# The first tile's first feed-forward on rows without the norm's root, with some first loads moved

### Which function is being tuned?

```python
def rmsnorm(x, g):
    y = xf * lax.rsqrt(jnp.mean(xf * xf, axis=-1, keepdims=True) + EPS)
    return (y * g.astype(jnp.float32)).astype(x.dtype)

def swiglu_ffn(x, w_gate, w_up, w_down):
    return (jax.nn.silu(x @ w_gate) * (x @ w_up)) @ w_down

def reference(...):      # x (8, 4096, 1024) float32, D_FF 2816
    x = x + 0.5 * swiglu_ffn(rmsnorm(x, ffn1_norm), ffn1_w_gate, ffn1_w_up, ffn1_w_down)
    x = x + hybrid_mixer(rmsnorm(x, mix_norm), ...)      # attention and pooling
    x = x + 0.5 * swiglu_ffn(rmsnorm(x, ffn2_norm), ffn2_w_gate, ffn2_w_up, ffn2_w_down)
    return rmsnorm(x, final_norm)
```

### What does the change do?

In the first tile's first feed-forward, `hT` holds x times the norm's weights only. The sum of squares is taken on TensorE after unit 0 instead of ahead of it, the root goes to `rr[:, 0]`, and for each of the 22 units VectorE multiplies the gate product by the root (into `uT`), ahead of Silu, and the up product by the root, ahead of `hid`. Units 1 to 7 are issued after the second quarter of x; the second tile of x after the seventh up product, the bias table and its two companions after the sixteenth, the third tile of x after the first tile's pooling. The squares and adds of the second tile's norm come two units later, and its sum one unit later.

```diff
             e.wait_ge(s_x0[3], 16)
+            e.wait_ge(p_up, 7)
             load_x(1)
+            e.wait_ge(p_up, 16)
             e.dma_start(out=invc[:]...)
             e.dma_start(out=etab[:]...)
             e.dma_start(out=far[:]...)
-            e.wait_ge(p_up, 12)
+            e.wait_ge(p_pool, 4)
             load_x(2)
...
                 if u == 1:
-                    e.wait_ge(s_x0[2], 16)
+                    e.wait_ge(s_x0[1], 16)
...
-                e.activation(out=acc[:, n % 2, :], in_=bank[sum_bank(i, n)], func=AF.Ln, scale=1.0 / D,
+                to = rr[:, 0, :] if (i, n) == (0, 0) else acc[:, n % 2, :]
+                e.activation(out=to, in_=bank[sum_bank(i, n)], func=AF.Ln, scale=1.0 / D,
                              bias=epsc[:, 0:1]).then_inc(a_rl, 1)
                 e.wait_ge(a_rl, R)
-                e.activation(out=acc[:, n % 2, :], in_=acc[:, n % 2, :], func=AF.Exp, scale=-0.5).then_inc(a_ri, 1)
+                e.activation(out=to, in_=to, func=AF.Exp, scale=-0.5).then_inc(a_ri, 1)
...
-                    e.wait_ge(p_gate, n + 1)
+                    if F == 0:
+                        e.wait_ge(v_gate, n + 1)
+                        gated = uT[:, j % 2, 16:16 + T]
+                    else:
+                        e.wait_ge(p_gate, n + 1)
+                        gated = bank[2 * (j % 3)]
...
-                    if following < NT and 11 <= j < 11 + NDC:
-                        if j == 11:
+                    at = 13 if F == 0 else 11
+                    if following < NT and at <= j < at + NDC:
+                        if j == at:
                             x_loaded(e, following)
-                        square(following, 0, j - 11)
+                        square(following, 0, j - at)
...
+            def hidden_first():
+                def scaled_gate(j):
+                    e.wait_ge(p_gate, j + 1)
+                    if j >= 2:
+                        e.wait_ge(a_silu, j - 1)
+                    e.tensor_tensor(out=uT[:, j % 2, 16:16 + T], in0=bank[2 * (j % 3)], in1=rr[:, 0, :],
+                                    op=ALU.mult).then_inc(v_gate, 1)
+                for j in range(NFC):
+                    if j == 0:
+                        e.wait_ge(a_ri, root_of(0, 0))
+                    scaled_gate(j)
+                    e.wait_ge(p_up, j + 1)
+                    up = uT[:, 2 + j % 2, 16:16 + T]
+                    link(e.tensor_tensor(out=up, in0=bank[2 * (j % 3) + 1], in1=rr[:, 0, :], op=ALU.mult))
+                    e.wait_ge(a_silu, j + 1)
+                    e.tensor_tensor(out=hid[:, j, :], in0=sg[:, j % 3, :], in1=up, op=ALU.mult).then_inc(v_hid, 1)
+                    if 14 <= j < 14 + NDC - 1:
+                        added(1, 0, j - 13)
...
-            for q in range(1, NDC):
-                added(0, 0, q)
             for q in range(NDC):
-                gained(0, 0, q)
-            hidden(0, 0, None, 1)
+                e.wait_ge(s_x0[q // 2], 16)
+                e.tensor_scalar(out=hT[:, 0, q, :], in0=xres[:, 0, q, :], scalar1=prm[:, G1 + q:G1 + q + 1], scalar2=None,
+                                op0=ALU.mult).then_inc(v_h, 1)
+                if q > 0:
+                    added(0, 0, q)
+            hidden_first()
...
-            summed(0, 0)
-            gate_up(0, 0, (1, 0), 20, none)
+            gate_up(0, 0, {0: (0, 0), 21: (1, 0)}, none)
```

More of the change, by code:

```diff
@@ L197, in build_program @@
         v_y = sem("dve_y")
+        v_gate = sem("dve_first_gate")
         block = E(nc.Block())
@@ L376, in gate @@
                     n = F * NFC + j
-                    e.wait_ge(p_gate, n + 1)
+                    if F == 0:
[4 more added lines that the diff above has]
+                        gated = bank[2 * (j % 3)]
                     if n >= 3:
                         e.wait_ge(v_hid, n - 2)
-                    e.activation(out=sg[:, n % 3, :], in_=bank[2 * (j % 3)], func=AF.Silu).then_inc(a_silu, 1)
-                    if following < NT and 11 <= j < 11 + NDC:
-                        if j == 11:
+                    e.activation(out=sg[:, n % 3, :], in_=gated, func=AF.Silu).then_inc(a_silu, 1)
+                    at = 13 if F == 0 else 11
+                    if following < NT and at <= j < at + NDC:
+                        if j == at:
                             x_loaded(e, following)
-                        square(following, 0, j - 11)
+                        square(following, 0, j - at)
             def project(i, early, late):
@@ L755, in summed, with gate_up @@
                 e.matmul(bank[sum_bank(i, n)], lhsT=ones, rhs=accb[:, n % 2, :], start=True, stop=True).then_inc(p_sum, 1)
-            def gate_up(i, f, hook, at, free):
+            def gate_up(i, f, hooks, free):
                 F = ffns.index((i, f))
@@ L783, in gate_up @@
                     ins.then_inc(p_up, 1)
-                    if hook is not None and j == at:
-                        summed(*hook)
+                    if j in hooks:
+                        summed(*hooks[j])
             def down(i, f, c, lo, hi, inside, free6, free7):
@@ L1003, in _ @@
             e.wait_ge(s_cb, 16)
-            summed(0, 0)
-            gate_up(0, 0, (1, 0), 20, none)
+            gate_up(0, 0, {0: (0, 0), 21: (1, 0)}, none)
             e.wait_ge(s_pw, 16)
             down(0, 0, -1, 0, 8, None, (), ((a_rl, root_of(1, 0)),))
-            gate_up(1, 0, (0, 1), 0, none)
+            gate_up(1, 0, {0: (0, 1)}, none)
             project(0, None, None, (held_hid(1, 0, 20),), (held_hid(1, 0, 22), (v_xf, 8), (a_rl, root_of(0, 1))))
@@ L1012, in _ @@
             project(1, (0, 2), None, ((v_xw, 6),), ((v_xw, 8),))
-            gate_up(0, 1, (2, 0), 20, (((a_ln, 16),), ((a_v, 6),), ((a_v, 8),)))
+            gate_up(0, 1, {20: (2, 0)}, (((a_ln, 16),), ((a_v, 6),), ((a_v, 8),)))
             down(0, 1, 1, 0, 8, None, ((a_pool, 8),), ((a_rl, root_of(2, 0)),))
@@ L1016, in _ @@
             for c in range(2, NT):
-                gate_up(c, 0, (c - 1, 2), 0, after_mix(c - 1))
+                gate_up(c, 0, {0: (c - 1, 2)}, after_mix(c - 1))
                 down(c, 0, -1, 0, 8, None, ((v_xw, 8 * c - 3),), ((a_rl, root_of(c - 1, 2)),))
-                gate_up(c - 1, 1, (c, 1), 0, none)
+                gate_up(c - 1, 1, {0: (c, 1)}, none)
                 project(c, None, (c + 1, 0) if c + 1 < NT else None, (held_hid(c - 1, 1, 20),),
@@ L1029, in _ @@
                     down(c - 1, 1, -1, HELD, 8, (HELD * NFC + 14, (c, 2)), ((v_xw, 8 * c + 5),), ((v_xw, 8 * c + 6),))
-            gate_up(NT - 1, 1, None, 0, after_mix(NT - 1))
+            gate_up(NT - 1, 1, {}, after_mix(NT - 1))
             summed(NT - 2, 3)
```

### What did one profiled run look like?

How to read it: one execution, slowest core, us unless ns; L and a number is a source line. 1 busy time by engine, 2 the same in 40 slices (tenths; PEclk the granted TensorE clock), 3 DMA queues, 4 the chain that set the end, 5 groups by cost and what they waited for, 6 DMA issues and landing times.

```text
span 2438.4 us, 35338 instructions; the slowest of 8 cores (2434.1 to 2438.4 us)
## 1 busy us (share of the span) xinstructions
PE 2337.4 (96%) x12122; PEld 1071.9 (44%) x12360; DVE 918.9 (38%) x1431; ACT 803.7 (33%) x1233; POOL 332.2 (14%) x630
## 2 busy tenths in 40 slices
PE   5999989999999999999999999999999999999997
PEld 2444444444444444444444444444444444444443
DVE  2232462452335513345134442344423444224523
ACT  2323442531245212452125421254212542125411
POOL 1111111111110111101111011110111111111110
PEclk9999999999999999999999999999999999999999
DMA  9999678689996899959999599985999869998496
GB/s 181 187 171 158 103 124 138 111 160 184 165 149 102 162 182 164 149 96 183 173 159 148 91 192 172 159 143 96 189 173 159 138 99 179 158 152 130 78 170 151
DMA packets 97083, 364.34 MB, mean 149 GB/s; under 512 B 11152, under 2 KB 11408, under 8 KB 95888
## 3 DMA queue, kind: packets, MB, share of 16 engines
q0 software_dynamic: 90144, 327.39, 83.3%
q1 hardware_dynamic: 6768, 34.66, 4.2%
HBM read 672.59 MB, written 16.78 MB: 283 GB/s over the span
## 4 chain that ended last, share of the span: by engine, by line
PE 85%; ACT 4%; DVE 4%; issue 3%; DMA 3%; another core or an unknown queue 0%; ACTq 0%; DVEq 0%; POOL 0%; SPq 0%; POOLq 0%
PE ps L778 24%; PE ps L781 24%; PE ps L859 23%; PE ps L901 3%; DMA wr<-w 2%; PE ps L813 2%; PE ps L836 2%; PE ps L919 1%; PE ps L991 1%; PE ps L967 1%; PE ps L840 1%; PE ps L975 1%; DVE ptmp L600 1%; DVE apT L611 1%; ACT expS L446 1%
## 5 line engine op out<-in xcount | busy, mean ns | idle before, releaser
L778 PE MATMUL ps<-hT,wr 128*128 128x512 bf16 x2754 | 665.6, 381 | 9.9 <-DMA wr<-w 3.6
L781 PE MATMUL ps<-hT,wr 128*128 128x512 bf16 x2766 | 662.9, 380 | 2.8
L859 PE MATMUL ps<-hid,wr 128*128 128x512 bf16 x2729 | 627.2, 380 | 9.8 <-issue 7.9
L335 POOL DMA_DIRECT2D wr<-w x624 | 330.8, 531 | 2065.2 <-PE ps L781 1031.2
L577 DVE TENSOR_TENSOR hid<-sg,ps 128x512 bf16<-128x512 f32 x352 | 241.9, 687 | 836.2 <-PE ps L781 791.4
L381 ACT ACTIVATE sg<-ps 128x512 f32<-128x512 f32 x352 | 208.6, 596 | 878.4 <-PE ps L778 860.1
L778 PEld LDWEIGHTS ps<-hT,wr 128*128 128x128 bf16 x2816 | 276.1, 98 | 344.3 <-issue 15.2
L781 PEld LDWEIGHTS ps<-hT,wr 128*128 128x128 bf16 x2816 | 276.2, 98 | 334.5 <-issue 4.2
L859 PEld LDWEIGHTS ps<-hid,wr 128*128 128x128 bf16 x2816 | 262.0, 98 | 323.9 <-issue 29.9
L360 ACT ACTIVATE sqr<-xres 128x512 f32<-128x512 f32 x224 | 139.7, 627 | 355.0 <-DVE xres L588 323.4
L588 DVE SCALAR_TENSOR_TENSOR xres<-ps,xres 128x512 f32<-128x512 f32 x128 | 87.9, 688 | 277.6 <-PE ps L859 276.8
(11 more groups left out here) (60 smaller groups left out, 1060.4 us busy)
## 6 DMA issues: line engine op xcount, KB each, us to landing
wr<-w POOLq DMA_DIRECT2D x624, 512.0 KB, 8.0
y<-xres SPq DMA_DIRECT2D x32, 512.0 KB, 12.8
xres<-x SPq DMA_DIRECT2D x7, 2048.0 KB, 16.0
xres<-x SPq DMA_DIRECT2D x4, 512.0 KB, 10.9
etab<-biasT SPq DMA_DIRECT2D x1, 1024.0 KB, 25.8
poolw_s<-poolw POOLq DMA_DIRECT2D x1, 128.0 KB, 35.6
cb_s<-cb POOLq DMA_DIRECT2D x1, 64.0 KB, 7.5
invc_s<-invc SPq DMA_DIRECT2D x1, 32.0 KB, 19.9
```

The source lines that it names most:

```text
L335: e.dma_start(out=wr[:, u % NW, :], in_=w_h[source(u)]).then_inc(s_w[u % NW], 16)
L778: ins = e.matmul(bank[b], lhsT=w[:, c, :], rhs=h[:, c, :], start=(c == 0), stop=(c == NDC - 1))
L781: ins = e.matmul(bank[b + 1], lhsT=w[:, NDC + c, :], rhs=h[:, c, :], start=(c == 0), stop=(c == NDC - 1))
L859: ins = e.matmul(bank[6 + d % 2], lhsT=blocks(unit_at["dn", i, f, t // 16])[:, t % 16, :], rhs=hid[:, fc, :], start=(fc == 0), stop=(fc == ...
```

### What were the times without the change?

| what | value |
|---|---|
| time, median of 3 (2437.61 to 2659.13) | 2438.94 us |
| the profiled execution: its time / its span | 2439.97 us / 2438.4 us (cores 2434.1 to 2438.4) |
| busy share TensorE / VectorE / ScalarE | 96% / 38% / 33% |
| weight unit (512 KB) from issue to landing, median | 8.0 us |
| a tile of x (2048 KB) from issue to landing, median | 16.0 us |

### What was predicted before the run?

Apart from its first 55 us the kernel was taken as TensorE-bound (96% busy); 6 us from the second unit's earlier start, 3.4 from a removed wait and 3 from clock summed to 12 us, predicting 2427 us, range 2420 to 2435.

### Did it help?

New time over old: 0.9951, so close to no change.

| what | before | after |
|---|---|---|
| time, median | 2440.53 us | 2428.12 us |
| ratio after to before, 95% interval | | 0.9951 [0.9939, 0.9964] |
| the profiled execution: its time / its span | 2439.97 / 2438.4 us | 2427.17 / 2425.6 us |
| spans of the eight cores | 2434.1 to 2438.4 us | 2423.3 to 2425.6 us |

The kernel is 12 us faster, half a per cent.

The account below looks back on a forecast made before the run.

Parts of the forecast that it names:

- a gain at the start lasts to the end: Whole kernel after the first 55 us: TensorE busy 96% of the span, so time gained early stays unless taken back downstream.
- The earlier start of the second unit: Opening: with sum, Ln and Exp off the path, the second unit starts some 6 us earlier than 30.89 us.
- The forecast's own terms: Opening: last quarter of x about 20 us, four slow gate products (half of 5.22 us), up product about 3; end near 25.
- The last quarter of x: Opening: sharing the DMA engines with weights 1 to 7, it was estimated to land at about 20 us instead of 17.
- the up product of the first unit: Opening, after the four slow gate products: put at about 3 us, ending near 25 us.
- The stall before the fifth unit and the slow clock behind it: Before unit 4, counting from 0: the 3.4 us weight wait should go, and 3 us of slow gate and up products.
- The two terms: First feed-forward: second unit some 6 us earlier, plus 3.4 us of wait and 3 us of slow clock at unit 4.
- the early start of the weights: Opening: weights 1 to 7 start at about 9 us and share DMA engines with x, its last quarter at about 20.
- VectorE's price: First feed-forward, 22 units: two more products of about 0.69 us each, 2.1 us of work per 3.46 us unit, hidden.
- The way to the other side: Middle of the weight stream: x(1) and table use up the four-unit lead, ScalarE waits, TensorE stalls and slows; 14 us lost, 2441 us.

### Why was the prediction right, and where its sum was luckier than its terms?

The main cause: the opening was bound both by the first norm, ahead of the first product, and by the weights behind it, and the change takes both away at once. The first down product starts 12.9 us earlier (97.70 instead of 110.58 us; 11.2 us on the mean of the eight cores), and the time falls by 12 us. The forecast was 2427 us, 2428.12 was measured.

- **That a gain at the start lasts to the end** was right. In six kernels (before, the change and four variants of it) the stretch from the first down product to the end took 2327.6 to 2328.1 us on the slowest core, whatever had gone before.
- **The earlier start of the second unit, forecast 6 us, was 8.2 us.** The forecast's own terms (20 us, four slow products of 2.6 us together, 3 us) make 25.6 us and so 5.3 us of gain, rounded up to 6. The last quarter of x was put at 20 us, and the first of its squares started at 18.4; and the up product of the first unit, put at 3 us, took 1.9 on the slowest core, where the products came at full rate earlier than I had assumed. That was luck: on four other cores of the same execution it took 3.3 to 3.6 us, and on the mean of the cores the second unit starts 7.5 us earlier.
- **The stall before the fifth unit and the slow clock behind it, forecast 6.4 us of gain, gave 4.7 us.** Before, the 21 units from the second on lost 7.0 us against full pace; after, they still lose 2.3. The forecast took the wait out of the sum and set nothing in its place; x(1), the second tile of x, and the bias table now take bytes from the weights in the middle of the stream, and there are waits of 1.47 us behind x(1) and 0.52 us behind the table. (With the same loads in the same places and the norm left ahead of the first product, TensorE starts 8.7 us later and never waits for them.) One term came out 2.2 us too small and the other 1.7 us too large: that the sum fits is luck.
- **The two terms were added as if each belonged to a part of the change.** They do not. With the loads put back and the root still out of the way the kernel took 2440.77 us, ratio 1.0004 [0.9993, 1.0014]: the second unit started 6.2 us earlier, and at the fifth unit 0.9 us were left, since its weights still landed only near 44 us. With the loads moved and the norm left ahead of the first product it took 2434.08 us, ratio 0.9979 [0.9967, 0.9990]. Apart, nothing and 5.1 us; together 12. The forecast holds only because the change does both.
- **What of the loads counts** was named only in half: the forecast spoke of x(1) and the table, and counted the early start of the weights only as a cost to the rest of x. Starting the weights at the third quarter of x again makes the span 5.9 us longer than with the change (4.6 us on the mean of the cores), putting x(1) and the table back in front 4.9 us (4.7). The third load move, that of the third tile of x, x(2), the forecast left out. Before, the slowest core lost little behind it (a wait of 0.23 us near 90 us), but on the mean of the cores 2.5 of the 5.3 us are lost from the ninth unit on, in waits of 0.2 to 3.1 us at 80 to 90 us and slow products behind some of them, while x(2) comes in. No run moves x(2) alone, so its share is not shown. The page "DMA: Bandwidth & Descriptors" of the Trainium skill, section "Issuing engines are not separate DMA queues", says that transfers started by different engines run on the same DMA engines and interleave. The traces agree: from 8 to 45 us x, x(1) and the table took 4.59 MB and the weights 2.93 before, 1.40 and 5.57 after.
- **VectorE's price** was hidden, as forecast: three operations of 0.69 us in a unit of 3.45 us, and after the first `hT` rows TensorE never waits for VectorE in the first 130 us.
- **The way to the other side**, that x(1) and the table in the middle of the stream eat the lead of about four units and stall TensorE by 14 us, was the right mechanism at a seventh of its size (2.0 us of waits, no fall of the clock). With the weights started late, and so 0.84 MB fewer of them moved by 45 us, the same place costs 3.79 us of wait and slow products. ScalarE never waited for x(1): issued at 43.63 and landed 14.4 us later, it was first squared at 69.17.

Left open: what moving x(2) alone is worth, and whether a still later or split x(1) would take the last 2 us; neither was tried.

### What carries over to other kernels?

Where a start is bound by a computation and by a stream of loads at once, taking the computation off the path alone can give nothing, as it did here; read from the trace when the n-th weight lands, and what that time would be for an engine that starts early, before adding gains up. A load that is not needed soon should wait until the first stream has a lead, and a hole in the GB/s line between two dependent transfers is worth filling, even where the effect shows only 40 us later. A stretch whose length is the same in every variant (here from the first down product on) shows where to stop looking. And where the slowest core is a different one in each kernel, look at the other cores too: a stall that the slowest one hardly has can be half of what the rest lose.

### What did the runs show of the hardware?

A wait for weights does not always slow TensorE: after the waits of 1.47 and 0.52 us in the changed kernel eight products kept 1.7 us (0.216 us each); after waits of 3.4 us (before), 3.79 us (the change with the weights started late) and 4.26 us (the change with all four loads put back) they came at half that rate. The granted clock of the 5 us behind the wait shows it, for the changed kernel and for the one with the weights started late, 1.00 and 0.54 (columns: stretch, its length, busy us of PE, PEld, DVE, ACT and POOL with counts, PEclk, DMA share, GB/s):

```profile
57.00:62.00 5.00, 3.54 (x17) 1.50 (x16) 2.08 (x3) 0.55 (x2) 0.53 (x1) 1.00 1.01 167
```

```profile
60.00:65.00 5.00, 5.00 (x14) 1.85 (x13) 0.69 (x1) 0.63 (x1) 0.00 (x0) 0.54 1.07 175
```

And for the change with all four loads put back, whose waits end at 24.73 and 34.29 us:

```profile
25.00:30.00 5.00, 5.00 (x16) 1.74 (x14) 1.66 (x3) 1.47 (x4) 0.00 (x0) 0.66 1.03 250
30.00:35.00 5.00, 0.74 (x3) 0.29 (x3) 1.38 (x2) 0.00 (x0) 0.53 (x1) 0.75 0.99 206
35.00:40.00 5.00, 5.00 (x14) 1.81 (x13) 0.69 (x1) 0.63 (x1) 0.00 (x0) 0.56 1.03 233
```

That column is not to be trusted at the very start. Before the change it reads 1.00 from 28 to 33 us, and the first six up products of the first unit there still followed each other by 0.43 us, twice the 0.216 us of full speed, as at 1.2 instead of 2.4 GHz. The rows are the stretch and two of the weight loads, one of which goes ahead of each product:

```profile
28.00:33.00 5.00, 5.00 (x19) 2.02 (x18) 0.69 (x1) 0.72 (x2) 0.54 (x1) 1.00 0.96 235
```

```profile
28.51 0.15 PEld L781 LDWEIGHTS ps<-hT,wr 128*128 128x128 bf16 x1 [0.28 <-issue]
28.94 0.15 PEld L781 LDWEIGHTS ps<-hT,wr 128*128 128x128 bf16 x1 [0.28 <-issue]
```

The page "TensorE: Matmul & The Clock Gate" of the Trainium skill, in "Seeing it yourself", warns that the clock's trace events have been seen to be unreliable. Here the spacing of the products is what decides.
